# One decoder step on eight cores: tokens loaded in two parts with the parameters, the first weight piece in four, fewer warm-ups, a raw block one piece sooner

## The chip, the cores and the metric

The kernel runs on one Trainium2 chip, the same program on all 8 cores, each with inputs of its own; the cores don't speak to each other. The metric is the device time in microseconds (us) of the slowest core. Cores 0 to 3 and cores 4 to 7 each share a die.

## What is computed

One layer of a hybrid decoder for 1024 prompt tokens (128 for each core) and 8 decode tokens (one for each core), with 1024 channels, in fp32. Cut to what matters:

```python
xn = rmsnorm(h, g_mix)
proj = xn @ w_in              # mLSTM q,k,v,o,i,f; conv B,C,x; attention q,k,v; 3 merge gates
ym = sigmoid(mo) * mlstm_chunkwise(mq, mk, mv, i_pre, log_f, C0, n0, m0)
yc = cb * conv3(cc * cx)      # depthwise, width 3
ys = stick_breaking(sq, sk, sv)          # 4 heads x 128, over all earlier tokens
pb = einsum('btnw,nwd->btnd', [ym, yc, ys], w_branch)
h = h + (sigmoid(gates) * pb).sum_over_branches @ w_out
h = h + square(relu(rmsnorm(h, g_mlp) @ w_up)) @ w_down
h = h + (p_l @ w_ple) * sigmoid(rmsnorm(h, g_ple) @ w_ple_gate)
y = rmsnorm(h, g_final)
```

## The kernel before, in words

Each core owns 128 prompt tokens, 2 tokens of halo ahead of them and one decode token: 131 columns (`NX`), feature-major in `h` (128 partitions x 8 blocks of 128 channels x 131). For mLSTM keys and values and for attention keys and values it also needs the up to 7 blocks of 128 tokens ahead of its own (the window, `x_pre`): these raw blocks are squared, normalised, split in a rounded part and a rest (`x_hi`, `x_lo`) and multiplied by split weights (`w_hi`, `w_lo`).

All weights stand in HBM in `w_pieces`: pieces of 16 tiles of 128x128 (1 MB, 8 KB to a partition), in the order `ORDER` in which TensorE uses them: mq0, mq1, mo0, mv0, mo1, cx0 and so on to the gate pieces at the end. A piece is one DMA into a slot of a ring in SBUF; pieces 0 to 2 have slots of `w_sb`, pieces 3 and 4 lie in `place_v_sb`, so the first five pieces need no slot to come free.

Queues at the start. SyncE (`SP`, line 322 on) issues in this order: the parameters (line 329, 44 KB, 352 bytes to a partition), the tokens `x_own` into `h` (line 330, 524 KB, 4192 bytes to a partition), pieces 1 and 2, raw block 0 (line 327, 512 KB), two small tables (lines 336 and 337), pieces 3 and 4, raw block 1, and from piece 5 on each piece when its slot's last reader is done. After which piece a raw block goes is written by hand in `WINDOW_AFTER`. Piece 0 comes on ScalarE's own queue (line 830), in two halves of 8 tiles (4 KB to a partition), with a semaphore each. The profile calls SyncE's queue q1, ScalarE's q10 and GpSimd's q0; all three run on the same 16 DMA engines of the core.

Engines at the start:

- GpSimd sets `ones` first, and TensorE then runs `WARM_UP` = 22 matmuls on it (line 536; an fp32 matmul is two records in the trace, so 44).
- VectorE waits for tokens and parameters and forms `xn = h * g_mix`, one 128x131 block after the other (line 1022). ScalarE squares all of `h` (line 834), VectorE sums the squares (line 1016).
- TensorE, `piece("mq", 0)`: waits for the first half of piece 0 and for each block of `xn`, 8 tiles into one accumulator, then for the second half, 8 more tiles. All of it is line 525 (32 records for a piece). Then a token sum by a matmul with ones (line 532), `mq1` and `mo0`, the token sum of raw block 0 (`pre_sums(0)`, line 532 again), `mv0`, `mo1`, `pre_sums(1)`, and the first window product (line 501).
- Raw block j: ScalarE squares it (line 850), VectorE sums the squares (line 1016), TensorE sums over channels (`pre_sums`), ScalarE makes the root of it (lines 788 and 790), VectorE normalises the block (line 1037), ScalarE and GpSimd split it (lines 859 and 400).

Late in the kernel, between `out` and `up`, VectorE copies four groups of the `ple` product out of the accumulators (line 1412) and, ahead of the second copy, sums the squares for the MLP's norm. Accumulators form a ring of 3, so the first group of `up` needs the second copy.

Of the kernel before, what the change touches and what calls it, by code (L numbers as in the profile page):

```python
# [20 lines left out]
F32 = mybir.dt.float32  # L21
F32R = mybir.dt.float32r
I32 = mybir.dt.int32
# [3 lines left out]
P = 128  # L27
# [43 lines left out]
X_RING = 5  # L71
WINDOW_AFTER = (2, 4, 5, 6, 7, 8, 9)
ACC = 3
WARM_UP = 22

# [48 lines left out]

AMONG_HEADS = ORDER[PIECE["g", len(HEAVY_PIECES)]:PIECE["branch", 2 * BRANCH_ORDER[2]]]
WINDOW_PARTS = ((0, 4), (4, NPRE))

# [25 lines left out]
def split_layer(nc, io):  # L153
    ctx = ExitStack()
    with ctx:
        def sb(name, shape, dt=F32):
            return ctx.enter_context(nc.sbuf_tensor(name + "_sb", shape, dt))
# [6 lines left out]
        def sem(name):  # L164
            if name not in sems:
                sems[name] = nc.alloc_semaphore(name=name)
            return sems[name]
# [5 lines left out]
        head_rows = sb("head_rows", [H, H, P])  # L173
        params = sb("params", [P, N_PARAMS])

# [4 lines left out]

        h = sb("h", [P, KD, NX])

# [106 lines left out]

        w_landed = [sem(f"w_landed{r}") for r in range(WIDE + EARLY)]  # L290
        acc_ready, acc_read, down_half = sem("acc_ready"), sem("acc_read"), sem("down_half")
        pre_ready, pre_read = sem("pre_ready"), sem("pre_read")
# [17 lines left out]
        with nc.Block() as block:  # L310

            @block.sync
            def _(sp):
# [14 lines left out]

                sp.dma_start(params[:, :], io["params"]).then_inc(sem("params_in"), 16)
                sp.dma_start(h[:, :, :], io["x_own"]).then_inc(sem("x_in"), 16)  # L330
                for p in range(1, NP):
# [120 lines left out]
            def _(pe):  # L452
# [52 lines left out]
                def piece(kind, i, last=None):  # L505

                    p = PIECE[kind, i]
                    if p:
                        pe.wait_ge(w_landed[SLOT[p]], LANDING[p])
                    else:  # L510
                        pe.wait_ge(sem("w_first"), 16)
                    g = GROUP[kind, i]
                    for blocks, starts, ends in groups_of(kind, i):
                        if starts and g >= ACC:
                            pe.wait_ge(acc_read, g - ACC + 1)
                        for b, tiles in enumerate(blocks):
                            if p == 0 and b == 1:
                                pe.wait_ge(w_landed[0], 16)
                            for t, (tile, k) in enumerate(tiles):
                                if p == 0 and b == 0:  # L520
                                    pe.wait_ge(sem("xn_ready"), k + 1)
                                if last and b == 0 and k == last[0] and starts and g == GROUP[kind, i]:
                                    pe.wait_ge(*last[1:])
                                x, n = operand(kind, i, k)
                                mm = nc.tensor.matmul(acc[:, g % ACC, b * n:(b + 1) * n], weights(p)[:, tile, :], x,  # L525
                                                      start=(starts and t == 0), stop=(ends and t == len(tiles) - 1))
                        mm.then_inc(acc_ready if ends else down_half, 1)
                        g += ends
# [257 lines left out]
            def _(sc):  # L786
# [41 lines left out]

                for done, tiles in ((sem("w_first"), slice(0, KD)), (w_landed[0], slice(KD, TILES))):
                    sc.dma_start(w[:, 0, tiles], io["w_pieces"][0][:, tiles.start * P:tiles.stop * P].rearrange("p (t n) -> p t n", t=KD)).then_inc(done, 16)  # L830
                sc.preload_act_table_set(EXP_LN)
                sc.wait_ge(sem("ones_ready"), 1)
                sc.wait_ge(sem("x_in"), 16)
                nc.scalar.activation(squares[:, :, :], h[:, :, :], ACT.Square).then_inc(sem("x_squared"), 1)
# [162 lines left out]
            def _(dve):  # L997
# [20 lines left out]

                dve.wait_ge(sem("x_in"), 16)
                dve.wait_ge(sem("params_in"), 16)  # L1020
                for k in range(KD):
                    nc.vector.tensor_scalar(xn[:, k, :], h[:, k, :], par("g_mix")[:, k:k + 1], None, ALU.mult).then_inc(sem("xn_ready"), 1)  # L1022
                dve.wait_ge(sem("x_squared"), 1)
# [384 lines left out]
                for g in range(KD // 2):  # L1408
                    if g == 1:
                        dve.wait_ge(sem("mlp_squared"), KD // 2)  # L1410
                        sum_blocks(squares[:, :, 0:NT], sq_sum[:, 0:NT], sem("mlp_sq_summed"))
                    nc.vector.tensor_copy(emb[:, 2 * g:2 * g + 2, :], accumulated("ple", 0, g=g)).then_inc(acc_read, 1)  # L1412
# [45 lines left out]

INPUTS = dict(x_own=((P, KD, NX), F32), x_pre=((NPRE, P, KD, P), F32), w_pieces=((NP, P, TILES * P), F32), w_if=((P, KD, 2 * H), F32),
              params=((P, N_PARAMS), F32), page_row=((P, PAGES + 1), I32), c_old=((P, H, P), F32), p_own=((P, KP, NT), F32),  # L1460
              cache_k=((N_PHYS * P, W), F32), cache_v=((N_PHYS * P, W), F32))
# [101 lines left out]
```

## Time and profile before

| | us |
|---|---|
| median of 3 runs | 509.9 (508.58 to 534.24) |
| time of the profiled execution | 509.26 |
| span of its slowest core (core 5) | 507.5 |
| spans of the 8 cores | 506.2, 504.7, 505.7, 502.8, 502.7, 507.5, 504.4, 506.0 |
| TensorE busy in the span | 495.3 (98%) |

The span goes from the first to the last instruction of a core; the time of the execution is 1.76 us more. Times in rows are us from the start of the core's span. A row of the timeline gives the start, the busy time, the engine, the source line, the operation with output and input, how many, and in brackets for how long the engine sat idle before it and what released it. "PEclk" is the TensorE clock granted, 1.00 being 2.4 GHz and 0.50 being 1.2 GHz.

### The profile page before, as it was taken

How to read it: one execution, taken by the hardware profiler on the slowest of the kernel's cores; microseconds unless marked ns; L12 is line 12 of the kernel's file. 1: busy time of each engine (PE TensorE's matmuls, PEld its weight loads, DVE VectorE, ACT ScalarE, POOL GpSimd, SP SyncE). 2: the span in 40 equal slices, each digit the busy share in tenths (PEclk: the TensorE clock that was granted, in tenths of full speed). 3: DMA queues.
4: the chain of work that ended last, by engine and by line, in shares of the span. 5: the costliest groups of instructions: out<-in, count | busy, mean ns of one | idle time of the engine just before them, and what ended most of it. 6: DMA issues, size and time to landing. Idle time of an engine off the chain costs nothing.

```text
span 507.5 us, 9293 instructions; the slowest of 8 cores (502.7 to 507.5 us)
## 1 busy us (share of the span) xinstructions
PE 495.3 (98%) x4100; PEld 484.5 (95%) x4100; DVE 157.1 (31%) x403; ACT 105.2 (21%) x211; POOL 74.7 (15%) x70
## 2 busy tenths in 40 slices
PE   5999999999999999999999999999999999999995
PEld 5989999999999998989999988999999999999995
DVE  0487644506450130101202063353321111101155
ACT  1144330212131420303020123320101011000033
POOL 3043322102220144343301000000000000000000
PEclk9799999999999999999999999999999999999999
DMA  7996626602615043140405076555878888888841
GB/s 221 308 345 245 216 85 207 249 2 63 219 44 165 1 154 118 52 156 22 165 1 167 1 276 251 200 187 178 318 262 309 277 316 283 302 283 297 276 139 42
DMA packets 16684, 93.91 MB, mean 185 GB/s; under 512 B 3076, under 2 KB 3716, under 8 KB 6660
## 3 DMA queue, kind: packets, MB, share of 16 engines
q1 hardware_dynamic: 14788, 87.81, 50.2%
q0 software_dynamic: 1280, 4.20, 2.7%
q10 hardware_dynamic: 576, 1.31, 1.2%
q8 instruction: 32, 0.52, 0.4%
q14 instruction: 8, 0.07, 0.0%
HBM read 91.72 MB, written 1.60 MB: 184 GB/s over the span
## 4 chain that ended last, share of the span: by engine, by line
PE 48%; issue 46%; DMA 2%; DVE 2%; ACT 1%; POOL 0%; POOLq 0%; SPq 0%; DVEq 0%; ACTq 0%
PE pre L501 20%; PE acc L525 17%; PE pre L484 8%; DMA h_sb<-x_own 2%; PE pre L637 1%; DVE w_lo_sb L1059 1%; POOL w_lo_sb L394 0%; DVE place_g_sb L1037 0%; PE m L532 0%; ACT w_hi_sb L844 0%; PE m L575 0%; DVE sq_sum_pre_sb L1016 0%; DVE place_n_sb L1455 0%; PE m L613 0%; PE m L781 0%
## 5 line engine op out<-in xcount | busy, mean ns | idle before, releaser
L525 PE MATMUL acc<-place_n_sb,w_sb 128*128 128x129 f32 (+1 forms) x992 | 118.7, 279 | 4.2 <-DVE place_n_sb L1022 4.2
L525 PEld LDWEIGHTS acc<-place_n_sb,w_sb 128*128 128x128 f32 x992 | 116.0, 195 | 5.4 <-issue 5.2
L501 PE MATMUL pre<-w_hi_sb,x_hi_sb 128*128 128x256 f32 (+1 forms) x336 | 95.9, 285 | 0.0
L501 PE MATMUL pre<-w_lo_sb,x_hi_sb 128*128 128x256 f32 (+1 forms) x336 | 94.7, 282 | 0.0
L501 PE MATMUL pre<-w_hi_sb,x_lo_sb 128*128 128x256 f32 (+1 forms) x336 | 94.7, 282 | 0.0
L501 PEld LDWEIGHTS pre<-w_hi_sb,x_lo_sb 128*128 128x128 f32 x336 | 63.6, 189 | 0.0
L501 PEld LDWEIGHTS pre<-w_hi_sb,x_hi_sb 128*128 128x128 f32 x336 | 63.4, 189 | 0.0
L501 PEld LDWEIGHTS pre<-w_lo_sb,x_hi_sb 128*128 128x128 f32 x336 | 63.3, 188 | 0.0
L525 PE MATMUL acc<-place_a_sb,w_sb 128*128 128x129 f32 x352 | 40.1, 274 | 0.0
L525 PEld LDWEIGHTS acc<-place_a_sb,w_sb 128*128 128x128 f32 x352 | 39.7, 191 | 0.0
L1059 DVE TENSOR_TENSOR w_lo_sb<-w_sb,w_hi_sb 128x1024 fp32r<-128x1024 f32 x7 | 8.6, 1226 | 85.7 <-ACT w_hi_sb L844 85.5
L449 POOL TENSOR_TENSOR place_s_sb<-h_sb 128x129 f32<-128x129 f32 x1 | 0.4, 400 | 232.1 <-DVE h_sb L1442 232.1
L525 PE MATMUL acc<-place_a_sb,w_wide_sb 128*128 128x129 f32 x288 | 33.1, 274 | 0.2 <-DVE place_v_sb L1412 0.2
L394 POOL TENSOR_TENSOR w_lo_sb<-w_sb,w_hi_sb 128x1024 fp32r<-128x1024 f32 x7 | 17.1, 2437 | 107.6 <-ACT w_hi_sb L844 107.6
L525 PEld LDWEIGHTS acc<-place_a_sb,w_wide_sb 128*128 128x128 f32 x288 | 32.5, 191 | 0.3 <-issue 0.3
L525 PE MATMUL acc<-u_sb,w_wide_sb 128*128 128x129 f32 x288 | 32.7, 274 | 0.0
L525 PEld LDWEIGHTS acc<-u_sb,w_wide_sb 128*128 128x128 f32 x288 | 32.4, 191 | 0.0
L525 PE MATMUL acc<-u_sb,w_sb 128*128 128x129 f32 x224 | 25.5, 274 | 0.0
L525 PEld LDWEIGHTS acc<-u_sb,w_sb 128*128 128x128 f32 x224 | 25.3, 191 | 0.0
L484 PE MATMUL pre<-x_hi_sb,w_hi_sb 128*128 128x512 f32 (+1 forms) x64 | 23.6, 368 | 0.0
L484 PE MATMUL pre<-x_lo_sb,w_hi_sb 128*128 128x512 f32 (+1 forms) x64 | 23.5, 367 | 0.0
L484 PE MATMUL pre<-x_hi_sb,w_lo_sb 128*128 128x512 f32 (+1 forms) x64 | 23.5, 367 | 0.0
(285 smaller groups left out, 552.8 us busy)
## 6 DMA issues: line engine op xcount, KB each, us to landing
w_sb<-w_pieces SPq DMA_DIRECT2D x51, 1024.0 KB, 6.0
w_wide_sb<-w_pieces SPq DMA_DIRECT2D x25, 1024.0 KB, 5.9
place_g_sb<-x_pre SPq DMA_DIRECT2D x5, 512.0 KB, 14.5
place_v_sb<-w_pieces SPq DMA_DIRECT2D x2, 1024.0 KB, 18.5
w_sb<-w_pieces ACTq DMA_DIRECT2D x2, 512.0 KB, 9.5
place_k_sb<-x_pre SPq DMA_DIRECT2D x2, 512.0 KB, 15.7
h_sb<-x_own SPq DMA_DIRECT2D x1, 524.0 KB, 10.3
k_own<-own_sk_sb SPq DMA_DIRECT2D x1, 258.0 KB
```

The costliest lines, as they stand in the source:

```text
L394: nc.gpsimd.tensor_tensor(w_lo[:, KD:TILES, 0:P], weights(p)[:, KD:TILES, :], w_hi[:, KD:TILES, 0:P].bitcast(F32), ALU.subtract).then_inc( ...
L449: nc.gpsimd.tensor_tensor(squares[:, KD - 2, 0:NT], h[:, KD - 2, OWN], h[:, KD - 2, OWN], ALU.mult).then_inc(sem("pool_squared"), 1)
L484: mm = nc.tensor.matmul(pre[:, n % 2, 0:(j1 - j0) * P].rearrange("p (j t) -> p j t", t=P), wp[:, b * KD + k, 0:P], xp[:, j0:j1, k, :], sta ...
L501: mm = nc.tensor.matmul(pre[:, n % 2, 0:2 * c].rearrange("p (b c) -> p b c", b=2), xp[:, j, k, :], wp[:, k:k + KD + 1:KD, 0:c], start=(k = ...
L525: mm = nc.tensor.matmul(acc[:, g % ACC, b * n:(b + 1) * n], weights(p)[:, tile, :], x, start=(starts and t == 0), stop=(ends and t == len( ...
L637: mm = nc.tensor.matmul(pair(pre[:, n // 2, :])[:, n % 2, :], mk_tok[:, j, n, :], mv_tok[:, j, n, :], start=(j == 0), stop=(j == NPRE - 1))
L1059: nc.vector.tensor_tensor(w_lo[:, 0:KD, 0:P], weights(p)[:, 0:KD, :], w_hi[:, 0:KD, 0:P].bitcast(F32), ALU.subtract).then_inc(sem("w_split ...
```

## The change

- Parameters and tokens become one input and one tensor in SBUF, `place_h` (612 + 524 floats to a partition in its two parts). SyncE still issues two DMAs: the first brings the parameters (88 floats) and token blocks 0 to 3 (2448 bytes to a partition), the second token blocks 4 to 7 (2096 bytes). VectorE waits for the second only ahead of block 4.
- Piece 0 comes in four DMAs of 4 tiles (2 KB to a partition), still on ScalarE's queue, each with a semaphore; TensorE waits for each ahead of its first tile.
- 15 warm-up matmuls for 22.
- `WINDOW_AFTER` starts (2, 3, 5, ...) for (2, 4, 5, ...): raw block 1 is issued ahead of piece 4, not behind it.
- Late in the kernel VectorE sums the squares of the MLP's norm after the second copy of `ple`, not after the first.

```diff
-WINDOW_AFTER = (2, 4, 5, 6, 7, 8, 9)
+WINDOW_AFTER = (2, 3, 5, 6, 7, 8, 9)
-WARM_UP = 22
+WARM_UP = 15
+FIRST_HALF = N_PARAMS + KD // 2 * NX
-        params = sb("params", [P, N_PARAMS])
+        place_h = sb("place_h", [P, N_PARAMS + KD * NX])
+        params = place_h[:, 0:N_PARAMS]
+        h = place_h[:, N_PARAMS:N_PARAMS + KD * NX].rearrange("p (k t) -> p k t", k=KD)
+        w_part = [sem(f"w_part{part}") for part in range(3)] + [w_landed[0]]
...
-                sp.dma_start(params[:, :], io["params"]).then_inc(sem("params_in"), 16)
-                sp.dma_start(h[:, :, :], io["x_own"]).then_inc(sem("x_in"), 16)
+                for half, columns in enumerate((slice(0, FIRST_HALF), slice(FIRST_HALF, N_PARAMS + KD * NX))):
+                    sp.dma_start(place_h[:, columns], io["x_own"][:, columns]).then_inc(sem(f"x_in{half}"), 16)
...
-                    else:
-                        pe.wait_ge(sem("w_first"), 16)
...
-                            if p == 0 and b == 1:
-                                pe.wait_ge(w_landed[0], 16)
                             for t, (tile, k) in enumerate(tiles):
+                                if p == 0 and tile % (KD // 2) == 0:
+                                    pe.wait_ge(w_part[2 * tile // KD], 16)
                                 if p == 0 and b == 0:
                                     pe.wait_ge(sem("xn_ready"), k + 1)
...
-                for done, tiles in ((sem("w_first"), slice(0, KD)), (w_landed[0], slice(KD, TILES))):
-                    sc.dma_start(w[:, 0, tiles], io["w_pieces"][0][:, tiles.start * P:tiles.stop * P].rearrange("p (t n) -> p t n", t=KD)).then_inc(done, 16)
+                for part in range(4):
+                    tiles = slice(part * KD // 2, (part + 1) * KD // 2)
+                    sc.dma_start(w[:, 0, tiles], io["w_pieces"][0][:, tiles.start * P:tiles.stop * P].rearrange("p (t n) -> p t n", t=KD // 2)).then_inc(w_part[part], 16)
...
-                sc.wait_ge(sem("x_in"), 16)
+                sc.wait_ge(sem("x_in0"), 16)
+                sc.wait_ge(sem("x_in1"), 16)
...
-                dve.wait_ge(sem("x_in"), 16)
-                dve.wait_ge(sem("params_in"), 16)
                 for k in range(KD):
+                    if k % (KD // 2) == 0:
+                        dve.wait_ge(sem(f"x_in{2 * k // KD}"), 16)
...
-                    if g == 1:
+                    if g == 2:
                         dve.wait_ge(sem("mlp_squared"), KD // 2)
                         sum_blocks(squares[:, :, 0:NT], sq_sum[:, 0:NT], sem("mlp_sq_summed"))
```

## Rows read from the trace of the kernel before

**Rows 1.** The page: busy time of TensorE, share of the span, records.

```profile
PE 495.3 (98%) x4100; PEld 484.5 (95%) x4100; DVE 157.1 (31%) x403; ACT 105.2 (21%) x211; POOL 74.7 (15%) x70
```

**Rows 2.** The view of the cores: span and mean granted clock.

```profile
core 0: 506.2 us, clock 0.995
...
core 4: 502.7 us, clock 0.998
core 5: 507.5 us, clock 0.992
```

**Rows 3.** The timeline of core 5, 0 to 32 us, all engines.

```profile
1.15 6.64 PE L536 MATMUL m<-ones_sb 128*128 128x128 f32 x44 [1.15 <-POOLq L365]
...
11.54 1.66 DVE L1022 TENSOR_SCALAR place_n_sb<-h_sb,params_sb 128x131 f32<-128x131 f32 x8 [11.54 <-DMA h_sb<-x_own]
...
11.97 6.66 PE L525 MATMUL acc<-place_n_sb,w_sb 128*128 128x129 f32 x32 [4.18 <-DVE place_n_sb L1022]
...
18.47 0.39 PE L532 MATMUL m<-sq_sum_sb,ones_sb 128*128 128x131 f32 x2
...
20.67 1.93 DVE L1016 TENSOR_REDUCE sq_sum_pre_sb<-place_k_sb 128x128 f32<-128x1024 f32 x1 [0.36 <-ACT place_k_sb L850]
...
25.84 0.39 PE L532 MATMUL m<-sq_sum_pre_sb,ones_sb 128*128 128x128 f32 x2
...
30.13 1.04 ACT L850 ACTIVATE place_k_sb<-place_g_sb 128x1024 f32<-128x1024 f32 x1
```

**Rows 4.** The timeline of core 4, 0 to 30 us, TensorE.

```profile
9.93 3.81 PE L525 MATMUL acc<-place_n_sb,w_sb 128*128 128x129 f32 x32 [1.42 <-DVE place_n_sb L1022]
13.57 0.39 PE L532 MATMUL m<-sq_sum_sb,ones_sb 128*128 128x131 f32 x2
...
22.06 7.42 PE L525 MATMUL acc<-place_n_sb,place_v_sb 128*128 128x129 f32 x64 [0.70 <-DMA place_v_sb<-w_pieces]
```

**Rows 5.** Core 5 by stretches of time: length, busy times, PEclk, DMA share, GB/s.

```profile
0.00:7.00 7.00, 5.85 (x39) 5.85 (x40) 0.00 (x0) 1.28 (x1) 4.09 (x22) 1.00 0.58 80
7.00:8.60 1.60, 0.79 (x8) 0.60 (x6) 0.00 (x0) 0.00 (x0) 0.00 (x0) 1.00 0.92 332
8.60:11.70 3.10, 0.00 (x0) 0.00 (x0) 0.16 (x1) 0.10 (x1) 0.00 (x0) 0.90 1.05 431
11.70:15.70 4.00, 3.73 (x17) 3.76 (x18) 3.48 (x10) 0.98 (x1) 0.00 (x0) 0.50 1.01 323
```

**Rows 6.** DMA queues of core 5, 130.3 to 132.2 us: packets, MB, share.

```profile
q1 hardware_dynamic: 72, 0.55, 69.1%
q0 software_dynamic: 75, 0.26, 33.8%
```

**Rows 7.** DMA queues of core 5, 8 to 9 us.

```profile
q10 hardware_dynamic: 50, 0.20, 51.2%
```

**Rows 8.** DMA queues of core 5, 11 to 12 us.

```profile
q1 hardware_dynamic: 59, 0.45, 110.5%
```

**Rows 9.** The timeline of core 0, 0 to 30 us.

```profile
12.01 5.45 PE L525 MATMUL acc<-place_n_sb,w_sb 128*128 128x129 f32 x32 [3.50 <-DVE place_n_sb L1022]
...
21.31 1.94 DVE L1016 TENSOR_REDUCE sq_sum_pre_sb<-place_k_sb 128x128 f32<-128x1024 f32 x1 [2.17 <-ACT place_k_sb L850]
...
24.67 0.39 PE L532 MATMUL m<-sq_sum_pre_sb,ones_sb 128*128 128x128 f32 x2
```

**Rows 10.** DMA issues of core 5: KB, us from issue to landing.

```profile
place_v_sb<-w_pieces SPq DMA_DIRECT2D x2, 1024.0 KB, 18.5
...
params_sb<-params SPq DMA_DIRECT2D x1, 44.0 KB, 7.3
```

**Rows 11.** The timeline of core 5, 32 to 48 us, TensorE.

```profile
34.60 0.49 PE L532 MATMUL m<-sq_sum_pre_sb,ones_sb 128*128 128x128 f32 x2 [1.22 <-DVE sq_sum_pre_sb L1016]
```

**Rows 12.** The timeline of core 5, 363 to 378 us.

```profile
370.35 3.81 PE L525 MATMUL acc<-place_a_sb,w_wide_sb 128*128 128x129 f32 x32 [0.16 <-DVE place_v_sb L1412]
```

**Rows 13.** DMA queues of core 5, 4 to 6 us.

```profile
q10 hardware_dynamic: 50, 0.20, 103.3%
```

More of the change, by code:

```diff
@@ L179, in split_layer @@
         w_if = sb("w_if", [P, KD, 2 * H])
-        h = sb("h", [P, KD, NX])
         place_n = sb("place_n", [P, KD * NX])
@@ L1456, in _ @@
                                             ALU.mult).then_inc(sem("y_ready"), 1)
-INPUTS = dict(x_own=((P, KD, NX), F32), x_pre=((NPRE, P, KD, P), F32), w_pieces=((NP, P, TILES * P), F32), w_if=((P, KD, 2 * H), F32),
-              params=((P, N_PARAMS), F32), page_row=((P, PAGES + 1), I32), c_old=((P, H, P), F32), p_own=((P, KP, NT), F32),
+INPUTS = dict(x_own=((P, N_PARAMS + KD * NX), F32), x_pre=((NPRE, P, KD, P), F32), w_pieces=((NP, P, TILES * P), F32), w_if=((P, KD, 2 * H), F32),
+              page_row=((P, PAGES + 1), I32), c_old=((P, H, P), F32), p_own=((P, KP, NT), F32),
               cache_k=((N_PHYS * P, W), F32), cache_v=((N_PHYS * P, W), F32))
@@ L1531 @@
         maps.append(dict(
-            x_own=np.ascontiguousarray(by_feature(own)), x_pre=np.ascontiguousarray(window), w_pieces=pieces, w_if=w_if,
-            params=np.ascontiguousarray(np.concatenate([params[n] for n in PARAMS], axis=1)),
+            x_own=np.ascontiguousarray(np.concatenate([params[n] for n in PARAMS] + [by_feature(own).reshape(P, KD * NX)], axis=1)), x_pre=np.ascontiguousarray(window), w_pieces=pieces, w_if=w_if,
             page_row=np.ascontiguousarray(np.concatenate([every(a(page_table)[c]), np.arange(P, dtype=np.int32).reshape(P, 1)], axis=1)),
```

## The prediction

> **What bounds the kernel now.** I read the page first: TensorE is busy for 98% of the span [rows 1]. So the time is TensorE's own work plus what stands ahead of it, and the change touches almost only the first 20 us. The view of the cores comes next: the same program takes 507.5 us on core 5 and 502.7 on core 4 [rows 2]. The timelines of the start say where these 4.8 us are made. Call E the start of the first token sum (line 532), which ends piece 0. It is 18.47 us on core 5 [rows 3] and 13.57 on core 4 [rows 4]. Span less E is 489.0 on core 5 and 489.1 on core 4, although core 4 lost 0.70 us to a late piece afterwards [rows 4]. **Behind E every core takes the same 489.0 us; the kernel's time is E on the slowest core, plus 489.0, plus the 1.76 us that the profiled execution (509.26) has beyond its span.** The median of the runs shown, 509.9, is 0.6 us above that execution.
>
> What makes E: on core 5 the warm-ups end at 7.8, VectorE waits for the tokens until 11.54, TensorE starts at 11.97, and piece 0 takes 6.66 us [rows 3]. On core 4 it starts at 9.93 and takes 3.81 [rows 4]; on core 0 5.45 [rows 9]. The difference is the clock: after an idle time of 1.42 us core 4 kept 2.4 GHz, after 3.50 and 4.18 us cores 0 and 5 fell to 1.2 GHz (0.50 in the stretch from 11.7 to 15.7 [rows 5]). So a lost clock cost 1.64 us on core 0 and 2.85 on core 5, beside the late start.
>
> **The change, part by part.** First what the DMA engines do, since that is what sets E. Bytes moved on core 5 by the stretches of [rows 5]: 0.56 MB by 7.0 us, 1.09 by 8.6, 2.43 by 11.7, 3.72 by 15.7. Before the change tokens, parameters and piece 0 are 1.62 MB, reached at 7.0 + 1.6 + 0.53/0.431 = 9.8 us; VectorE started at 11.54. The last engine and the semaphore so lag the mean by 1.7 us, and I use this lag below.
>
> *Two token parts.* The first has 313 KB, and the first quarter of piece 0 262 KB, side by side on two queues: 0.575 MB, moved at 7.05 us, landed at 8.75. VectorE starts there, TensorE 0.43 later (as 11.97 stands to 11.54 [rows 3]) at 9.2: a start 2.8 us sooner. The second part and the second quarter: 1.10 MB, 8.6 + 1.7 = 10.3 us. Tiles 0 to 7 are then done by about 12 at the low clock.
>
> *Piece 0 in quarters.* This is where the plan goes wrong, I think. The queues take turns by packet, not by bytes: where SyncE's queue brought 8 KB packets of weights beside GpSimd's 4 KB packets, 72 packets of the one went with 75 of the other, 0.55 MB against 0.26 [rows 6]. A DMA has one packet to a partition, 8 to an engine. Before, piece 0 had 2 x 8 packets an engine (4 KB each), and ahead of piece 1 SyncE's queue had 8 (parameters) + 8 (tokens): 16 against 16, so piece 0 was through before the big packets of piece 1 came to bear. Now piece 0 has 4 x 8 packets of 2 KB, and SyncE's queue still has 16 ahead of piece 1. After 16 turns half of piece 0 is there. The third quarter then takes turns with all of piece 1 and the fourth with all of piece 2, at 8 KB for each 2 KB. The fourth quarter is through when 0.58 + 1.05 + 2.10 = 3.73 MB are.
>
> By the measured rates that is at 15.7 us [rows 5], landed at 17.4. By unhindered packets it is sooner: an 8 KB packet takes 1.105 x 16/59 = 0.30 us [rows 8], a 4 KB one 0.512 x 16/50 = 0.16 [rows 7], so a 2 KB one about 0.08; 16 turns of 0.38 are 6.1 us from 8.6, and with the lag it lands at 16.4. Ends 16.4 and 17.4; I take 16.9. The third quarter lands at 11.7 + 1.7 = 13.4. If the turns are not so, the cost is gone altogether (rival B).
>
> The Trainium skill has a rule that speaks against this edit (DMA: Bandwidth & Descriptors, Queues, rings and completion order): each engine goes round the queues that have work and changes over only at packet boundaries. By it the hold of the last two quarters is certain and rival B has no chance. The skill's price for one DMA (same page, Anatomy of one DMA — SWDGE (gpsimd) path: some 2.0 us plus bytes over 436 GB/s) goes the other way: by that estimate the first token part would land 2.7 us after its issue and rival B's time would come out. The trace disagrees in the opening: 44 KB took 7.3 us [rows 10].
>
> *What is late then.* With the fourth quarter at 16.9, 4 tiles are left: a quarter of 3.6 us, 0.9 at full clock. TensorE has by then been idle from about 5.5 (end of 15 warm-ups: 15/22 of 6.64 is 4.5 after 1.15) to 9.2, and again for more than a microsecond ahead of the third quarter and two ahead of the fourth. Idle times of that size took the clock on cores 0 and 5. I expect 1.2 GHz at 16.9, and the loss until it is back between the two seen, 1.64 and 2.85 (nothing and 3.5 are the outer bounds: core 4 lost nothing). I take 2.2.
>
> E counted at full clock is 16.9 + 0.9 + 2.2 = 20.0 against 18.47.
>
> *Fewer warm-ups.* They end 2 us sooner, and TensorE waits for tokens either way: 0, with the tokens' DMA as cover. Had tokens come before 7.8, they would gain; the price is in the clock and counted above.
>
> *Pieces 1 and 2* land by 16.9 too and so don't wait; *raw block 0* follows the same 3.7 MB as before, so lands as before. On core 5 its sum was ready at 22.60 and used at 25.84, on core 0 at 23.25 and used at 24.67 [rows 3, 9]; with a later E the cover grows. This counts only in rival B.
>
> *Raw block 1 sooner, piece 4 later.* The block's square on ScalarE (30.13) comes back to back with the step before it, with no wait for the DMA [rows 3]: gain 0. Piece 4 is later by 0.52 MB at 323 GB/s, 1.6 us. The two pieces 3 and 4 landed 18.5 us after issue at the median [rows 10], about 27 for piece 4, wanted at 25.84 + 0.2 + 3.6 = 29.7; 1 us stays, and behind it TensorE waits 1.22 us for a sum of VectorE anyway [rows 11]. Cost 0; were that cover gone, at most 1.6.
>
> *The sum moved behind the second copy.* The first group of `up` waited 0.16 us for that copy [rows 12]; now it doesn't, and the sum is 0.4 later for a matmul that comes 3.6 us after. Gain 0.16 (bounds 0 and 0.2).
>
> *SyncE's issues* stay the same in number; ScalarE issues two more DMAs ahead of its table load, a microsecond, hidden behind the wait for tokens. The added waits of TensorE have only piece 0's own tiles queued behind them.
>
> Sum: 489.0 + 20.0 + 1.76 - 0.16 = 510.6 us, 1.3 above the profiled execution and 0.7 above the median. (A measurement of this kernel tells about 2%, 10 us, from no change.)
>
> **Case A, the forecast (0.50):** as above, 509.5 (16.4 and 1.64) to 511.8 (17.4 and 2.85).
>
> **Rival C, held, but the clock stays (0.15).** The gaps could be short enough, as core 4's was. Then 16.9 + 0.9 is E: 508.4. For it: none of the new idle times behind 9.2 is as long as the 3.50 and 4.18 that lost it. Against: there are several, and they add up.
>
> **Rival B, on the other side: nothing is held (0.22).** Piece 0's quarters all come with the tokens, because a queue may take several small packets for one big one, or big ones start late. TensorE runs from 9.2, even at low clock done by 9.2 + 6.66 = 15.9, and the token sum of raw block 0 becomes the bound: it can start no sooner than 23.25 on core 0, 1.4 sooner than now, so core 0 has 504.8, and core 5, with 2.6 us won, 504.9. With 1.76 and 0.16 that is 506.5, faster by 2.8. It decides as soon as the fourth quarter lands before about 13. For it: bytes of tokens and weights before piece 1 are the same as ever. Against: [rows 6].
>
> **Rival D, the opening is paid by packet (0.10).** From 4 to 6 us a 4 KB weight packet took 1.033 x 2 x 16/50 = 0.66 us [rows 13] against 0.16 later. Some 120 packets so slowed cost each engine 120 x 0.5/16 = 3.8 us. I took the slow opening as a thing of time. If it goes by packets, the 256 more small ones may each pay it, and up to 3.8 us come on top: 514.4. It decides from about 60 more slowed packets (1.9 us). Against: the 352-byte packets of the parameters passed by the dozen beside them.
>
> Something else: 0.03.
>
> **How the numbers follow.** The time is case A's, 510.6. The range 506.2 to 512.6 takes in A, C and most of B, and leaves out D and small tails of A and B, some 0.2. No case reaches 2% on either side, so faster 0.01, same 0.98, slower 0.01.
>
> **What would show it.** Right: in the timeline TensorE starts near 9 on the slow cores and piece 0 falls into groups, with waits for piece 0's DMAs that end near 13 and 17; E at 17.5 to 19.5 on all cores, closer together than now; PEclk 0.50 around 17 to 20; the 489.0 behind it unchanged. The packets of q10 go on to about 16 us instead of 10. Wrong: q10 done by 11 us and E at 13 to 16 (B); a full clock behind 17 (C); q10 beyond 18 (D). What would overthrow the whole sum is a stretch behind E that is no longer 489.0, for instance a wait for piece 4 or a raw block.

## The result and the profile after

The changed kernel takes 513.2 us (median of 6 executions) against 509.9 before; run side by side the ratio is 1.0084, 95% interval 1.0068 to 1.01, and 1.0092 (1.0077 to 1.0106) in a second comparison. That is slower by 0.8%, inside what counts as the same, as forecast. But 513.2 lies 2.6 us above the 510.6 forecast and 0.6 above the top of the range. (Some executions run with a lower clock on two or four of the cores; the ratios leave them out, and of profiles such cores are counted in the table of the end alone.)

The profiled execution took 513.16 us. The view of the cores, which answers to [rows 2]:

```profile
core 0: 511.2 us, clock 0.987
core 1: 510.2 us, clock 0.986
core 2: 511.4 us, clock 0.987
core 3: 510.0 us, clock 0.986
core 4: 508.6 us, clock 0.990
core 5: 511.1 us, clock 0.987
core 6: 507.8 us, clock 0.990
```

The cores stand closer together than before (3.6 us from the first to the last, 4.8 before) and all have a lower mean clock. The timeline of the slowest core, 2, in the lines that answer to [rows 3]; E is now line 533:

```profile
1.15 6.09 PE L537 MATMUL m<-ones_sb 128*128 128x128 f32 x30 [1.15 <-POOLq L368]
...
6.13 0.88 DVE L1025 TENSOR_SCALAR place_n_sb<-place_h_sb 128x131 f32<-128x131 f32 x4 [6.13 <-DMA place_h_sb<-x_own]
...
7.08 1.06 PE L526 MATMUL acc<-place_n_sb,w_sb 128*128 128x129 f32 x8
...
10.35 1.16 PE L526 MATMUL acc<-place_n_sb,w_sb 128*128 128x129 f32 x8 [2.21 <-DMA w_sb<-w_pieces]
...
14.17 2.09 PE L526 MATMUL acc<-place_n_sb,w_sb 128*128 128x129 f32 x8 [2.67 <-DMA w_sb<-w_pieces]
...
17.36 2.09 PE L526 MATMUL acc<-place_n_sb,w_sb 128*128 128x129 f32 x8 [1.09 <-DMA w_sb<-w_pieces]
...
19.24 0.65 PE L533 MATMUL m<-sq_sum_sb,ones_sb 128*128 128x131 f32 x2
...
28.64 0.39 PE L533 MATMUL m<-sq_sum_pre_sb,ones_sb 128*128 128x128 f32 x2
```

The split does what it says: VectorE and TensorE start about 5 us sooner than on core 5 before. Not all of that is the edit's: on cores 0, 2, 5 and 7 VectorE starts 5.0 to 5.3 us sooner than before and on the others 1.0 to 2.0, and it is those four whose DMA opens faster here than before (138 to 144 GB/s in the first 6.4 us against 70 to 90, the others 94 to 102 against 131 to 184). Then TensorE waits three times for the rest of piece 0, 6.0 us in all, where it had waited 4.2 for the tokens. The fourth quarter starts at 17.36 here (16.7 to 18.1 over the cores) and E lies between 18.6 and 20.0 on all of them, where it was 13.6 to 18.5. The fast cores of before have lost their lead, since the hold is nearly the same on each.

The views of the DMA queues of core 2, from 10 to 12 us and then from 16 to 18 (packets, MB, share); they answer to [rows 6 to 8]:

```profile
q1 hardware_dynamic: 71, 0.52, 76.0%
q10 hardware_dynamic: 71, 0.13, 18.8%
```

```profile
q1 hardware_dynamic: 378, 0.63, 104.2%
q10 hardware_dynamic: 9, 0.01, 1.4%
```

This is the turn by packets: 71 against 71 packets, but four times the bytes for SyncE's queue, and q10 (piece 0) is done only at about 16.5 us.

The clock, by stretches of core 2 (length, busy times, PEclk, DMA share, GB/s), which answers to [rows 5]:

```profile
0.00:6.40 6.40, 5.25 (x24) 5.25 (x25) 0.27 (x2) 1.28 (x1) 4.09 (x22) 1.00 0.67 144
6.40:13.20 6.80, 2.90 (x24) 2.51 (x22) 3.56 (x10) 1.08 (x1) 0.00 (x0) 1.00 0.98 284
13.20:23.40 10.20, 8.13 (x36) 7.83 (x37) 2.39 (x3) 1.63 (x3) 0.00 (x0) 0.50 1.00 345
```

The clock falls to 1.2 GHz at 13.2 us, behind idle times of 2.2 and, from 11.5 on, 2.7 us, and stays there for 10.2 us. The fourth quarter takes 1.88 us instead of 0.9 (17.36 to 19.24), and from E to block 0's sum it is 9.40 us (19.24 to 28.64), where core 5 before took 7.37 (18.47 to 25.84 [rows 3]). So the low clock costs 0.98 + 2.03 = 3.0 us on core 2, and 1.7 to 3.0 by the same count over the cores.

The last surprise is at the other end. SyncE's queue, issue of the first stores of y, core 2 after:

```profile
505.86 1.01 SPq L360 DMA_DIRECT2D y_own<-place_n_sb  x2
```

and core 5 before:

```profile
503.45 1.01 SPq L357 DMA_DIRECT2D y_own<-place_n_sb  x2
```

From there to the end of the span it is 5.54 us after (511.4 less 505.86) and 4.05 before (507.5 less 503.45), for the same four stores of 129 KB. The same stores in GB/s, slice by slice: core 5 before from 503 to 508 us,

```profile
GB/s 0 0 0 0 0 0 0 0 0 8 182 314 347 331 355 355 314 363 355 322 355 322 256 50 0 0 0 0 0 0 0 0 0 0 0 0 0 0 0 0
```

and core 2 after from 505.8 to 512:

```profile
GB/s 0 0 0 0 0 47 293 360 320 353 326 227 193 160 153 220 233 193 127 80 107 20 0 0 0 0 0 0 0 0 0 0 0 0 0 0 0 0 0 0
```

Before, the stores run at some 340 GB/s to their end. After, they start at that rate and then fall to between 80 and 233.

The whole account of the slowest core, from these rows: fourth quarter starts 17.36, its tiles 0.90 at full clock, clock 3.01, then 489.0 as before, 1.49 more at the end, and 0.39 less between block 0's sum and the y stores (477.22 against 477.61 us): 511.4, the span. The wait of 0.16 us [rows 12] is gone, and the wait of 1.22 us for VectorE's sum [rows 11] is still there at 37.39.

Core 2 is the slowest only through its end. Core 7 issues y later and ends sooner, 4.18 us after it:

```profile
506.42 1.01 SPq L360 DMA_DIRECT2D y_own<-place_n_sb  x2
```

With 4.05 us from the issue to the end on every core, core 7 would be the slowest, at 510.5, and the execution would take 512.2. So of the 1.5 us that core 2 loses at its end, 0.9 us count for the whole kernel.

### The profile page after: what moved, and what is told of

It reads as the page before. It is cut to its first block, busy times and chain, and to the rows that moved or that the text cites. A ratio compares the mean times of both kernels' runs of the same rounds, so it can differ in the third digit from the quotient of the medians.

```text
span 511.4 us, 9267 instructions; the slowest of 8 cores (507.8 to 511.4 us)
## 1 busy us (share of the span) xinstructions
PE 496.1 (97%) x4086; PEld 484.9 (95%) x4086; DVE 157.4 (31%) x403; ACT 105.1 (21%) x211; POOL 74.7 (15%) x70
## 4 chain that ended last, share of the span: by engine, by line
PE 47%; issue 45%; DMA 3%; DVE 2%; ACT 1%; POOL 0%; ACTq 0%; POOLq 0%; DVEq 0%
PE pre L504 20%; PE acc L526 16%; PE pre L487 8%; DMA w_sb<-w_pieces 3%; PE pre L638 1%; DVE w_lo_sb L1062 1%; POOL w_lo_sb L397 0%; PE m L533 0%; DVE place_g_sb L1040 0%; ACT w_hi_sb L847 0%; PE m L576 0%; DVE sq_sum_pre_sb L1019 0%; ACTq L832 0%; DVE place_n_sb L1458 0%; PE m L614 0%
## 5 line engine op out<-in xcount | busy, mean ns | idle before, releaser
L526 PE MATMUL acc<-place_n_sb,w_sb 128*128 128x129 f32 (+1 forms) x992 | 120.3, 281 | 6.0 <-DMA w_sb<-w_pieces 6.0
## 6 DMA issues: line engine op xcount, KB each, us to landing
place_v_sb<-w_pieces SPq DMA_DIRECT2D x2, 1024.0 KB, 16.5
```

## The experiments

My theory, called H in the expectations: piece 0 is held because its small packets take turns with big ones, TensorE's idle times on the way cost the clock, and both come from the quarters. The rivals stand in each expectation beside it. From the fourth run on a second question joins: whether the time that is lost behind E lies in the stores of y at the very end, or ahead of them. Each run is compared with the kernel before on the same chip (509.1, 509.2 and 508.8 us on three chips, 522.9 on a fourth, named below).

**Piece 0 in halves.** Against the changed kernel:

```diff
-                for part in range(4):
+                for part in range(2):
...
-                                if p == 0 and tile % (KD // 2) == 0:
+                                if p == 0 and tile % 8 == 0:
```

> The changed kernel, only with piece 0 back in two DMAs of 8 tiles. Theory H (small packets of piece 0 take turns with the 8 KB packets of pieces 1 and 2, and the last quarters are held): piece 0's queue then has 16 packets an engine against 16 of the tokens, it is through by 10 to 11 us, the first token sum starts at 12 to 15 us in place of 20, and the time falls from 513.2 to about 506.5 (505 to 508.5). Rival K (the loss is mostly the clock, from the shorter warm-ups): the halves land sooner but TensorE stays at 1.2 GHz to 23 us, and the time is 510 to 511.

Measured: 507.64 us, ratio 0.9975 (0.9964 to 0.9987). The timeline of its slowest core, 4:

```profile
7.68 1.13 PE L526 MATMUL acc<-place_n_sb,w_sb 128*128 128x129 f32 x8 [0.66 <-DVE place_n_sb L1025]
10.55 3.02 PE L526 MATMUL acc<-place_n_sb,w_sb 128*128 128x129 f32 x24 [1.74 <-DVE place_n_sb L1025]
13.48 0.49 PE L533 MATMUL m<-sq_sum_sb,ones_sb 128*128 128x131 f32 x2
...
21.66 0.49 PE L533 MATMUL m<-sq_sum_pre_sb,ones_sb 128*128 128x128 f32 x2 [0.55 <-DVE sq_sum_pre_sb L1019]
22.38 3.84 PE L526 MATMUL acc<-place_n_sb,place_v_sb 128*128 128x129 f32 x32 [0.22 <-DMA place_v_sb<-w_pieces]
27.43 3.84 PE L526 MATMUL acc<-place_n_sb,place_v_sb 128*128 128x129 f32 x32 [1.21 <-DMA place_v_sb<-w_pieces]
```

With 16 packets an engine instead of 32 the hold is gone: no wait for piece 0 on this core, E at 13.48, and the time is within the 505 to 508.5 expected. The new bounds are the one that rival B of the prediction named, raw block 0 (its sum is waited for, 0.55 us), and one that it did not, pieces 3 and 4 behind it (0.22 and 1.21 us). The hold is confirmed.

**Quarters 3 and 4 on SyncE's queue.** Against the changed kernel, ahead of pieces 1 and 2, and in ScalarE's loop:

```diff
+                for part in range(2, 4):
+                    tiles = slice(part * KD // 2, (part + 1) * KD // 2)
+                    sp.dma_start(w[:, 0, tiles], io["w_pieces"][0][:, tiles.start * P:tiles.stop * P].rearrange("p (t n) -> p t n", t=KD // 2)).then_inc(w_part[part], 16)
                 for p in range(1, NP):
...
-                for part in range(4):
+                for part in range(2):
```

> The changed kernel with four quarters as before, but quarters 3 and 4 issued on SyncE's queue, behind the tokens and ahead of piece 1. Theory H: nothing big stands ahead of them, so it is as fast as with halves, 506.5 (505 to 508.5). Rival S (four DMAs of 256 KB are slow in themselves, whatever the order): the quarters still land at 14 to 18 us and the time stays at 512 to 514.

Measured: 508.52 us, 0.9996 (0.9985 to 1.0006), E at 11.8 to 16.7. On no core are the third and fourth quarter waited for; the second, still on ScalarE's queue, is, for 1.2 us on core 2. So the same four small DMAs cost no hold when they don't stand beside 8 KB packets: small packets are not slow in themselves here. The time is just above the 505 to 508.5 expected, since the gain is spent again, on later landings and at the end: on core 2 it is 487.37 us from E to the issue of y, 2.4 more than on core 5 before, and 5.93 from there to the end. Core 2:

```profile
10.62 2.95 PE L529 MATMUL acc<-place_n_sb,w_sb 128*128 128x129 f32 x24 [1.16 <-DMA w_sb<-w_pieces]
13.40 0.39 PE L536 MATMUL m<-sq_sum_sb,ones_sb 128*128 128x131 f32 x2
14.79 7.42 PE L529 MATMUL acc<-place_n_sb,w_sb 128*128 128x129 f32 x64 [1.00 <-DMA w_sb<-w_pieces]
23.34 0.49 PE L536 MATMUL m<-sq_sum_pre_sb,ones_sb 128*128 128x128 f32 x2 [1.13 <-DVE sq_sum_pre_sb L1022]
24.52 3.84 PE L529 MATMUL acc<-place_n_sb,place_v_sb 128*128 128x129 f32 x32 [0.68 <-DMA place_v_sb<-w_pieces]
```

**Piece 0 in eighths.**

```diff
-                for part in range(4):
+                for part in range(8):
```

> The changed kernel with piece 0 in eight DMAs of 2 tiles (1 KB packets, 64 an engine). Theory H: 48 of the 64 take turns with what follows the tokens on SyncE's queue, pieces 1 and 2, raw block 0, two tables and piece 3, so the last eighth lands about when piece 3 does, 21 to 23 us in place of 17.4 to 18.1; the time is 517 (515 to 519). Rival S with a cost for each small DMA and no turns: last eighth at most 1 or 2 us later, 513.5 to 515. If nothing is held: no later than now, 513.

Measured: 520.0 us (519.5 over the three executions that the ratio rests on), 1.021 (1.0182 to 1.0238); the last eighth's tiles start at 23.1 to 26.0, on core 2:

```profile
13.91 1.23 PE L526 MATMUL acc<-place_n_sb,w_sb 128*128 128x129 f32 x4 [4.84 <-DMA w_sb<-w_pieces]
19.13 1.23 PE L526 MATMUL acc<-place_n_sb,w_sb 128*128 128x129 f32 x4 [3.99 <-DMA w_sb<-w_pieces]
...
25.55 1.23 PE L526 MATMUL acc<-place_n_sb,w_sb 128*128 128x129 f32 x4 [1.78 <-DMA w_sb<-w_pieces]
26.57 0.65 PE L533 MATMUL m<-sq_sum_sb,ones_sb 128*128 128x131 f32 x2
```

Halves, quarters, eighths: E at 12.3 to 16.7, 18.6 to 20.0, 24.1 to 26.6. The direction is that of the hold. The size is beyond the 515 to 519 that I had expected: the last eighth comes 2 to 3 us later than the 21 to 23 of the expectation. Why it is so much is open.

**The clock kept by fillers.** Against the changed kernel: 22 warm-ups, and 8, 14 and 11 more products of the ones tile ahead of quarters 2, 3 and 4. The hold stays.

```diff
+FILL = {4: 8, 8: 14, 12: 11}
...
+                                if p == 0 and tile in FILL:
+                                    for _ in range(FILL[tile]):
+                                        nc.tensor.matmul(m1[:, 0:P], ones[:, :], ones[:, :], start=True, stop=True)
```

> The changed kernel with 22 warm-ups and with 8, 14 and 11 more of them ahead of the second, third and fourth quarter's waits, so that TensorE does not sit idle: the hold is left, the clock kept. Theory H with the loss of the clock as a second term (3.3 to 4.3 us behind the fourth quarter on the slowest cores): quarters land at 14.8 and 18 as now, the token sum starts at about 19, the granted clock is 1.00 from 8 us on, and the time is 509.8 (509 to 511). If the clock is no term: 513 or more.

Measured: 513.26 us, 1.0086 (1.007 to 1.0102): as slow as the changed kernel, a clear miss of the 509 to 511 expected. Yet the clock did what it should: the granted clock is full on every core until the last slice. On core 7, the slowest:

```profile
15.67 1.06 PE L530 MATMUL acc<-place_n_sb,w_sb 128*128 128x129 f32 x8
16.56 2.62 PE L522 MATMUL m<-ones_sb 128*128 128x128 f32 x22
19.02 1.06 PE L530 MATMUL acc<-place_n_sb,w_sb 128*128 128x129 f32 x8
19.91 0.39 PE L537 MATMUL m<-sq_sum_sb,ones_sb 128*128 128x131 f32 x2
...
504.51 1.01 SPq L361 DMA_DIRECT2D y_own<-place_n_sb  x2
```

The fourth quarter takes 0.89 us, and from E to the y stores it is 484.60 us, where core 5 before took 484.98. But the fillers put the quarters about 1 us later, and from the issue of y to the end it is 7.19 us in place of 4.05. So the end has to be looked at by itself.

**Without the stores of y.** The four stores are taken out, and the last wait counts four fewer:

```diff
-                    sp.dma_start(io["y_own"][:, 2 * part:2 * part + 2, :], y[:, 2 * part:2 * part + 2, :]).then_inc(sem("stored"), 16)
...
-                sp.wait_ge(sem("stored"), 16 * 13)
+                sp.wait_ge(sem("stored"), 16 * 9)
```

The first three, before, changed and filled, ran with a kernel of halves (raw blocks in the order of before, 20 warm-ups) on a chip whose granted clock had long stretches near 0.81, with the kernel before at 522.9 us.

> The kernel before, which leaves out the four stores of y at the end (the span then ends with VectorE's last multiplication). Used as the base for the next two. On the slowest core of its profile the stretch from the first y store's issue to the end was 4.05 us, and VectorE ends 0.98 us after that issue, so the time is about 3.1 us less than before: ratio 0.994. Both theories expect this.

> The changed kernel without the four stores of y. Theory W (part of the loss is made at the end: the stores took 5.5 us from issue to end on the slowest core in place of 4.05, as the cores now end closer together): against the kernel before without the stores the loss is 2.5 to 3.0 us (0.5 to 0.6%) in place of 4.3 (0.84%); ratio to the kernel before 0.999 to 1.0. Rival O (all of the loss stands at the start, and the longer end is chance of the one profiled execution): the loss against the kernel before without stores stays at 4.3 us, ratio to the kernel before 1.002 to 1.003.

> The kernel with fillers (hold left, clock kept) without the four stores of y. Theory W: in its profile seven cores issued their first y store within 0.6 us of one another and the end took up to 7.2 us; without it the time is 1.1 to 1.8 us above that of the kernel before without stores, ratio to the kernel before 0.996 to 0.998. Rival O: it stays 4.3 us above it, 1.002 to 1.003.

> Towards a faster version: the changed kernel with piece 0 in two halves, raw block 1 back behind piece 4 (with halves piece 4 came 1.21 us late on the slowest core), and 20 warm-ups (three cores had lost the clock after idle times of 1.7 to 2.2 us). Theory: the hold is gone, the clock is kept on all cores, piece 4 comes in time; 505.5 (504.5 to 507), 1 to 2 us below the version with halves. Rival: raw block 0, which has to be squared and summed by 21 to 23 us, is the bound whatever is done ahead of it, and the time stays at 507 to 508.

Measured, as ratios to the kernel before with stores: 0.9946 (0.9929 to 0.9962), 1.0047 (1.0032 to 1.0061), 1.0017 (0.9994 to 1.004), and halves 0.9993 (0.9976 to 1.0009). Without stores the loss is 1.0047/0.9946, 1.0%, as large as with them elsewhere; that is above what either theory of the end gave, and the filled kernel's 1.0017 is where rival O put it. Taken alone, these runs speak against a part of the loss at the end. The low stretches disturb sizes of this kind, so I count these four as open. The changed kernel itself, before and changed without stores, and the same kernel of halves went to a chip with the usual 509.2 us:

> The changed kernel again, as the partner of the next two in one call. 1.0084 times the kernel before on a chip that grants 0.99 of the clock; with the 0.81 stretches of the last call's chip 1.008 to 1.010.

> The kernel before without the four stores of y, again beside its partners: 0.994 of the kernel before. What the stores cost it is 0.6% (3.1 us).

> The changed kernel without the four stores of y, again. Theory W: the stores cost the changed kernel 4.5 us against 3.1 before, so it is 0.999 to 1.0 of the kernel before, and its loss against the kernel before without stores is 0.5 to 0.6%. Rival O: its loss without stores is 0.84% as with them, 1.002 to 1.003 (the last call, on a chip with stretches at 0.81, gave 1.0047 over 0.9946, which speaks for O).

> The version with halves, raw block 1 behind piece 4 and 20 warm-ups, again: on a chip at 0.99 of the clock 505.5 to 507 (0.993 to 0.997 of the kernel before). In the last call it was 0.9993 on a chip whose clock fell to 0.81 for stretches from 19 us on; if that is the same here, raw block 0 is the bound and it stays at 0.998 to 1.0.

Measured: 1.0092 (1.0077 to 1.0106); 0.9944 (0.9932 to 0.9957); 1.0014 (1.0005 to 1.0024); halves 507.99 us, 0.9973 (0.9961 to 0.9985). The stores cost 0.56% before and 0.78% after, so 1.1 us of the loss is made at the end and 3.5 us ahead of it. That lies between what the two theories of the end gave: the stores carry a part, and the smaller one. With 0.10 to 0.15% either way on each ratio, the 1.1 us by itself only leans that way; it agrees with the 0.9 us that the profile of the changed kernel gives. The kernel of halves had been expected at 505.5 to 507 and stays above that.

**The edits one by one, and the filled kernel without stores.** The kernel before with the quarters alone (load, semaphores and waits as in the change), with `WARM_UP = 15` alone, with `WINDOW_AFTER = (2, 3, 5, 6, 7, 8, 9)` alone; and the filled kernel less the y stores.

> The kernel before with one edit: piece 0 in four DMAs of 2 KB packets with a semaphore each; tokens, parameters, 22 warm-ups and the order of pieces and raw blocks as before. SyncE's queue still has 16 packets an engine ahead of piece 1, so the turns are those of the changed kernel. My theory (the quarters alone carry the loss): fourth quarter's tiles start at 16.5 to 18.2 us, E at 18.5 to 20 on every core, the rest behind E 489 to 492, time 512 to 514, ratio to the changed kernel within 0.3%. Rival (the split tokens, the fewer warm-ups or the earlier raw block are needed for the loss, the last by a stall somewhere behind E): E as here but the rest at 489.0 and the time 510 to 511; or E at 13 to 18 as before and 509 to 510.

Measured: ratio 1.0113 (1.0095 to 1.013), from two executions of 514.2 and 514.7 us, slightly more than the whole change. Core 4, the slowest of cores 0 to 5 (span 512.6):

```profile
11.22 3.22 PE L524 MATMUL acc<-place_n_sb,w_sb 128*128 128x129 f32 x16 [3.07 <-DVE place_n_sb L1022]
15.13 2.09 PE L524 MATMUL acc<-place_n_sb,w_sb 128*128 128x129 f32 x8 [0.69 <-DMA w_sb<-w_pieces]
18.27 2.09 PE L524 MATMUL acc<-place_n_sb,w_sb 128*128 128x129 f32 x8 [1.05 <-DMA w_sb<-w_pieces]
20.15 0.65 PE L531 MATMUL m<-sq_sum_sb,ones_sb 128*128 128x131 f32 x2
```

The quarters alone carry the loss. TensorE starts up to 4 us later than in the changed kernel and still gets to the fourth quarter at the same time: the sooner start that the token split buys is worth nothing while the hold stands.

> The kernel before with 15 warm-ups in place of 22. TensorE is idle from about 5.6 in place of 7.8 until the tokens at 9.9 to 12.0. If fewer warm-ups cost only clock: cores that kept it (E 13.6 on core 4 before) lose it, E there grows by 1.6 to 2.8, while the slowest cores had lost it already and change by 0 to 0.5: time 509 to 510, ratio 1.000 to 1.002. If they bring something at the end of the kernel too, since cores then end closer together (as the rival for the end says), the y stores take 4 us and more and the time is 510.5 to 511.5.

Measured: 509.11 us in the one execution of eight that can be compared, beside a median of 508.75 for before, and so without an interval. On cores 2 to 7 of its profile E is 15.2 to 17.6 and the longest span 507.3. Inconclusive; nothing points to a cost.

> The kernel before with one edit: raw block 1 after piece 3 in place of after piece 4. My prediction priced this at nothing (piece 4 1.6 us later with 1 us of cover, and a sum of VectorE waited for anyway): 509.2, ratio 0.999 to 1.001. Rival: piece 4 is late on the cores that start early (they use it 4 us sooner), which costs them up to 1.6 us but not the slowest; or the slowest too, 510.8, ratio 1.003.

Measured: 508.6 us, 0.9998 (0.9987 to 1.0009). The order of raw block 1 and piece 4 costs nothing. Its profile holds the best sight of the end. The view of the cores:

```profile
core 4: 506.2 us, clock 0.994
core 5: 506.4 us, clock 0.995
...
core 7: 507.6 us, clock 0.992
```

Cores 4 and 5 have E at 15.45 and 15.46 and issue y at 500.44 and 500.63. Both then need 5.76 us to the end of their spans, while core 7, whose neighbour 6 stored 4.2 us before it, needs 3.79.

> The filled kernel (clock kept at full by fillers, hold left in place) without the four stores of y: their work at the end is left out. With stores it took 513.26 although its clock was full and its cores' E 18.9 to 20.3; the first y packet to the end of span took 6.4 us in place of 3.3. If the whole miss of that run (3.5 us over the 509.8 expected) lay in its E (1 us late) and in the stores (3 us), the time without them is 507.5 to 508.5, 1.2 to 2.2 below the changed kernel without stores (509.67). If the stores have nothing to do with it (something before the last stores is slower), it is 509.5 to 510.5, as the changed kernel without stores.

Measured: 508.54 us, 0.9994 (0.9985 to 1.0004), as expected if the miss of the filled kernel lay in its E and its stores. With stores that kernel is at 1.0086 (on another chip), so they cost 0.92%, 4.7 us. And where the stores don't blur it, keeping the clock is worth 1.0014 less 0.9994, 0.2% or 1.0 us (again two chips, each against the kernel before on its own), although the fillers put the quarters about 1 us later.

**The end over all profiles.** For the 12 kernels with y stores whose profiles I have, before and after among them (96 cores), I took from the timelines the time from the issue of y to the end of the span, and how far away the same issue was on the neighbour in the pairs 0 and 1, 2 and 3, 4 and 5, 6 and 7 (all spans taken to begin together):

```
neighbour's issue   cores   issue to end, mean (least to most)
under 0.3 us        12      6.5 us (5.8 to 7.2)
0.3 to 0.8          8       5.3    (4.7 to 5.9)
0.8 to 1.5          32      4.8    (3.9 to 5.7)
1.5 and more        44      4.1    (3.8 to 5.3)
```

Other pairings don't sort the times so: with pairs 0 and 2, 1 and 3 and so on, the 20 cores under 0.3 us reach from 3.9 to 7.2. Before, all neighbours were 1.5 to 4.8 us apart and all eight ends took 3.8 to 4.1. After, they are 1.0, 1.1, 1.5 and 2.5 apart; the filled kernel's last two pairs are 0.13 apart and take 6.5 to 7.2. The rows thus point to neighbours that slow one another when they store at once. That is read from the pattern and not shown by an experiment: no run moves the stores of one core away from those of its neighbour, and the means also hide the order, as cores 4 and 5 after are 1.5 us apart and take 4.27 and 5.26. What the two share isn't in the trace. The Trainium skill (HBM Reference, Specifications (TRN2)) states that the two cores of a pair share one stack's bandwidth, some 358 GB/s for each when both stream. The pairs agree with that; the size doesn't by itself, since core 2 fell to between 80 and 233 GB/s.

## Why the prediction was right or wrong

*What bounds it, and the direction.* Right: slower by a little, through the hold of piece 0's last quarters. Halves lose nothing, eighths lose 11 us, the last two quarters on SyncE's queue lose nothing, and quarters alone lose what the change loses.

*First part, start of TensorE.* Forecast 8.75 and 9.2; measured 6.13 and 7.08 on core 2, and 6.1 to 9.1 and 6.9 to 9.5 over the cores. I had used core 5's slow opening for all; the four cores that opened fast here have VectorE at 6.1 to 6.4, the others at 7.5 to 9.1. It had no effect, since the later quarters were waited for.

*Warm-ups.* Forecast to end at about 5.5, by 15/22 of 6.64 us. On core 2 the 15 take 6.09 us (5.0 to 6.5 over the cores) and the first quarter follows without idle time, so the idle stretch up to 9.2 that the clock's term counted wasn't there. The scaling was wrong because warm-ups are not alike: in the records of core 5 before they begin 0.21 us apart up to 4.3 us and 0.11 apart behind it, and on core 2 here the step comes only at 6.4 (PEclk reads 1.00 on both sides of it).

*Second and third quarter.* Forecast to land at 10.3 and 13.4; their tiles start at 10.3 to 11.2 (on seven cores; on core 1 they follow the first quarter's without a gap) and 13.5 to 15.1.

*Fourth quarter.* Forecast 16.9 (16.4 to 17.4), measured 17.36 on core 2 and 16.7 to 18.1 over the cores, on five of them above the upper end. The mechanism was right and the size 0.5 too small on core 2, 1.2 on core 7. The rule of the Trainium skill cited there (DMA: Bandwidth & Descriptors, Queues, rings and completion order) held, 71 packets against 71; rival B, nothing held, fell.

*The clock.* Mis-sized: I took 2.2 us and bounded it by what cores 0 and 5 had lost, 1.64 and 2.85. It was 3.0 on core 2, beyond my upper bound, and 2.8 on core 7. Those two cores had one idle time and then dense work. Here the clock fell while waits were still to come, so that the last quarter (0.98) and most of piece 1 (2.03) ran at 1.2 GHz. Rival C fell.

*"The 489.0 behind it unchanged."* This is the step that failed: its part took the time out of the range. Behind the clock's share, 477.6 us of it did stay (even 0.4 less), but the last 4.05 became 5.54 on core 2. I had read the equal 489.0 on eight cores as a property of the program. By the table of the end it also rested on neighbours ending 1.5 us or more apart, and that came from their unequal E, which I had myself forecast to draw together. The runs without stores put this term at 1.1 us and the profile at 0.9 for the whole kernel, 1.5 for core 2 by itself.

*Moved sum, raw block 1, warm-ups, ScalarE's issues.* Priced at -0.16 and nothing. The moved sum was priced too low, beyond its bound of 0.2: from block 0's sum to the issue of y it is 477.2 us on all eight cores with it; without it 477.6 to 477.8 on all eight before and 477.6 on six cores with the block's order alone. Besides the wait of 0.16, the products of `ple` ahead of it shorten: from their start to the first of `up` it is 3.58 us on core 2 (369.26 to 372.84) where core 5 before took 3.90 (366.45 to 370.35). The block's order alone comes out at nothing; for the fewer warm-ups alone nothing shows, without an interval.

*Rival D.* 513.2 comes near its 514.4 by another way. The opening was not slower by packets: in the first 6.4 us the four slower cores moved 94 to 102 GB/s where the four slower ones before had 70 to 90, and on core 2 q10 was through at about 16.5 us, not beyond 18.

*The sum.* For core 2, 510.6 + 0.5 (quarter) + 0.8 (clock) + 1.5 (end) - 0.2 (the moved sum) = 513.2. What the kernel would have taken with the end as before goes by core 7: 510.6 + 1.2 (quarter) + 0.6 (clock) - 0.2 = 512.2, inside the range, and the end adds 0.9. So the larger part of the miss, 1.6 us, is the two sizes at the start, and the part that no bound of mine allowed for is the end.

## What to carry to other kernels

Before cutting a DMA into smaller ones, count the packets of each queue that runs beside it: a queue of small packets beside one of big packets gets the smaller share of bytes by just the ratio of their sizes. Here two halves with the tokens split (507.6 and 508.0 us, 0.9975 and 0.9973) beat both kernels, if only by a quarter of a per cent (on the chip of 522.9 us, 0.9993, no difference shows), and quarters lose 0.8%.

An edit that makes all cores alike may not be free at the end, if they store together there. If the stretch behind a change is taken as constant because it is the same on all cores, ask what their spread was doing for it.

## What was not expected of the hardware

- The same four stores of y took 3.8 to 4.1 us from issue to the end on all cores before and 5.8 to 7.2 on the 12 cores whose neighbour issued them within 0.3 us.
- The clock, once down (at 13.2 us on core 2, 10.9 to 14.0 over the cores), stayed at 1.2 GHz for 10.2 us on six cores and 6.8 on cores 4 and 6. On core 2 the last 6.0 of them (17.36 to 23.4) had TensorE at work without a wait.
- In both profiles one core of each pair of neighbours opens slowly and the other fast (0 to 6.4 us): before 70 to 90 GB/s on cores 0, 2, 5 and 7 and 131 to 184 on 1, 3, 4 and 6; after 94 to 102 on 1, 3, 4 and 6 and 138 to 144 on the others. Before, the slow openers are the four cores with the latest E (16.8 to 18.5 against 13.6 to 15.8). Why, and what chooses the core, is open.
- One of the chips ran the kernel before at 522.9 us, with stretches of the granted clock near 0.81 from some 20 us on.
